# Feed-forward up and gate products: weights stationary and 256 tokens streaming, or tokens stationary and 512 weight columns streaming

## The edit

The slabs of a step no longer hold gate columns in one and up columns in the other: each holds half of the feature chunks, with 256 gate and 256 up columns beside each other. A unit is now a tile of 128 tokens: 24 products, each with a 128x128 tile of activations stationary and 512 weight columns streaming into a whole bank. SiLU and the multiplication give the hidden tile with tokens on the partitions; TensorE turns it by two 128x128 transposes into the gate half of the unit's own bank; ScalarE casts the high part from there and VectorE subtracts for the low part. The transposes stand between the units in the first step and inside the down products (after groups 3 and 7, in the last but one step after 1 and 4) in the others. The orders of ScalarE and VectorE are changed to match. The down products stay as they were.

```diff
     if k in ("gate", "up"):
-        return part(a["ffn_w_in"][s[1], s[2]], s[3], F if k == "up" else 0)
+        w, at = a["ffn_w_in"][s[1], s[2]][(k == "up") * D // 2:][:D // 2], s[3] * STEP
+        return rows(np.concatenate([w[:, at:at + STEP], w[:, F + at:F + at + STEP]], axis=1), KC // 2)
...
-            def part_product(u, i, j, k, f, w_part, v, n, start, stop):
-
-                wt = (hi_slab if w_part == "hi" else low_view)(i + j)
-                return nc.tensor.matmul(ps[:, u % 3, j * T1:j * T1 + n], wt[:, k, f * P:(f + 1) * P], v[:, k], start=start,
+            def up_product(u, i, k, w_part, v, start, stop):
+
+                wt = (hi_slab if w_part == "hi" else low_view)(i + k // 4, 4)
+                return nc.tensor.matmul(ps[:, u % 3, :], v[:, k, u % 2 * P:(u % 2 + 1) * P], wt[:, k % 4], start=start,
...
+            def up_unit(u, i):
+
+                if u >= 3:
+                    pe.wait_ge(s["hid_done"], u - 2)
+                for k in range(KC):
+                    if k % 4 == 0:
+                        pe.wait_ge(s["w_lo"], split_at[i + k // 4] + 1)
+                    up_product(u, i, k, "hi", hh_hi, k == 0, False)
+                    up_product(u, i, k, "lo", hh_hi, False, False)
+                    mm = up_product(u, i, k, "hi", hh_lo, False, k == KC - 1)
+                mm.then_inc(s["up_done"], 1)
...
+            def turn_hidden(u):
+
+                pe.wait_ge(s["hid_mul"], u + 1)
                 for f in range(2):
-                    for j in range(2):
-                        pe.wait_ge(s["w_lo"], split_at[i + j] + 1)
-                        for k in range(KC):
-                            mm = part_product(f, i, j, k, f, "lo", hh_hi, n, False, k == KC - 1)
-                    mm.then_inc(s["up_done"], 1)
-
-            def up_split(t, i, n, fs=range(2)):
-
-                for f in fs:
-                    u = 2 * t + f
-                    if u >= 3:
-                        pe.wait_ge(s["hid_done"], u - 2)
-                    for j in range(2):
-                        if f == 0:
-                            pe.wait_ge(s["w_lo"], split_at[i + j] + 1)
-                        hi, lo = hi_slab(i + j), low_view(i + j)
-                        cols = slice(f * P, (f + 1) * P)
-                        for k in range(KC):
-                            mm = thirds(ps[:, u % 3, j * T1:j * T1 + n], hi[:, k, cols], lo[:, k, cols], hh_hi[:, k],
-                                        hh_lo[:, k], k == 0, k == KC - 1)
-                    mm.then_inc(s["up_done"], 1)
+                    mm = nc.tensor.transpose(ps[:, u % 3, f * P:(f + 1) * P], hid[:, u // 2 % 2, u % 2, f * P:(f + 1) * P],
+                                             ident)
+                mm.then_inc(s["hid_turn"], 1)
 
             def down_split(q, t, i, n, a):
+
+                turns = {0: (), 1: (1, 4)}.get(FFN_STEPS - 1 - a, (3, 7))
...
                     mm.then_inc(s["y_done"], 1)
+                    if d in turns:
+                        turn_hidden(2 * t + 2 + turns.index(d))
                     if a == FFN_STEPS - 1:
...
-                            up_split(t + 1, slab, n)
+                            for tile in range(2):
+                                if a == 0:
+                                    turn_hidden(2 * t + tile)
+                                up_unit(2 * t + 2 + tile, slab)
                             slab += 2
                         down_split(q, t, slab, n, a)
...
+            def hidden_hi(u):
+
+                act.wait_ge(s["hid_turn"], u + 1)
+                nc.scalar.copy(hid_hi[:, u // 2 % 2, :, u % 2 * P:(u % 2 + 1) * P],
+                               ps[:, u % 3, 0:STEP].rearrange("p (f n) -> p f n", f=2)).then_inc(s["hid_cast"], 1)
...
+                    silu(2 * t)
+                    silu(2 * t + 1)
+                    hidden_hi(2 * t)
+                    for a in range(1, FFN_STEPS):
+                        t += 1
+                        for i in seq[2 + 3 * a:4 + 3 * a]:
+                            split_hi(i)
+                        if a == 1:
+                            hidden_hi(2 * t - 1)
+                        silu(2 * t)
+                        for i in seq[4 + 3 * a:5 + 3 * a]:
+                            split_hi(i)
+                        if first and a in (4, 6):
+                            rope_turn(a // 2 - 2)
+                        silu(2 * t + 1)
+                        hidden_hi(2 * t)
+                        hidden_hi(2 * t + 1)
+                    t += 1
...
-            def hidden_split(t, n):
-
-                for f in range(2):
-                    u = 2 * t + f
-                    v, v_hi = hid[:, t % 2, f, 0:n], hid_hi[:, t % 2, f]
-                    dve.wait_ge(s["silu_done"], u + 1)
-                    link(nc.vector.tensor_tensor(v, sil[:, f, 0:n], ps[:, u % 3, T1:T1 + n], ALU.mult))
-                    link(nc.vector.tensor_copy(v_hi, v))
-                    nc.vector.tensor_tensor(hid_lo[:, t % 2, f], v, v_hi.bitcast(F32), ALU.subtract)\
-                        .then_inc(s["hid_done"], 1)
+            def hidden_rows(u):
+
+                dve.wait_ge(s["silu_done"], u + 1)
+                nc.vector.tensor_tensor(hid[:, u // 2 % 2, u % 2, 0:STEP], sil[:, u % 2, 0:STEP], ps[:, u % 3, STEP:],
+                                        ALU.mult).then_inc(s["hid_mul"], 1)
+
+            def hidden_lo(u):
+
+                dve.wait_ge(s["hid_cast"], u + 1)
+                tile = slice(u % 2 * P, (u % 2 + 1) * P)
+                nc.vector.tensor_tensor(hid_lo[:, u // 2 % 2, :, tile], ps[:, u % 3, 0:STEP].rearrange("p (f n) -> p f n", f=2),
+                                        hid_hi[:, u // 2 % 2, :, tile].bitcast(F32), ALU.subtract).then_inc(s["hid_done"], 1)
...
-                    hidden_split(t, n)
+                    hidden_rows(2 * t)
+                    hidden_rows(2 * t + 1)
+                    hidden_lo(2 * t)
                     for a in range(FFN_STEPS):
-                        for i in seq[5 + 3 * a:8 + 3 * a]:
+                        for i in seq[5 + 3 * a:7 + 3 * a]:
+                            split_lo(i)
+                        if a == 0:
+                            hidden_lo(2 * t + 1)
+                        if a + 1 < FFN_STEPS:
+                            hidden_rows(2 * t + 2)
+                        for i in seq[7 + 3 * a:8 + 3 * a]:
                             split_lo(i)
                         if a + 1 < FFN_STEPS:
-                            hidden_split(t + 1, n)
+                            hidden_rows(2 * t + 3)
                         _, lo, hi = ada_share(st[1], st[2], a)
-                        for i in range(hi - lo):
-                            sum_slab(dve, slab_at[q] + share_slab(st[1], st[2], a) + i)
+                        sums = [slab_at[q] + share_slab(st[1], st[2], a) + i for i in range(hi - lo)]
+                        for i in sums[:1]:
+                            sum_slab(dve, i)
+                        if a + 1 < FFN_STEPS:
+                            hidden_lo(2 * t + 2)
+                        for i in sums[1:]:
+                            sum_slab(dve, i)
+                        if a + 1 < FFN_STEPS:
+                            hidden_lo(2 * t + 3)
                         if first and a in (2, 4):
```

More of the change, by code:

```diff
@@ L540, in build @@
             "h_hi", "h_lo", "hq_hi", "hq_lo",
-            "up_done", "silu_done", "hid_done", "y_done", "y_added", "aside_in", "proj_done", "proj_act",
+            "up_done", "silu_done", "hid_mul", "hid_turn", "hid_cast", "hid_done", "y_done", "y_added", "aside_in", "proj_done", "proj_act",
             "proj_dve", "rope_ready", "out_done", "pe_step", "act_step", "dve_step",
@@ L1707, in thirds, with up_first @@
                 return nc.tensor.matmul(out, w_lo, v_hi, start=False, stop=stop, skip_group_check=True)
-            def part_product(u, i, j, k, f, w_part, v, n, start, stop):
-                wt = (hi_slab if w_part == "hi" else low_view)(i + j)
-                return nc.tensor.matmul(ps[:, u % 3, j * T1:j * T1 + n], wt[:, k, f * P:(f + 1) * P], v[:, k], start=start,
+            def up_product(u, i, k, w_part, v, start, stop):
+                wt = (hi_slab if w_part == "hi" else low_view)(i + k // 4, 4)
+                return nc.tensor.matmul(ps[:, u % 3, :], v[:, k, u % 2 * P:(u % 2 + 1) * P], wt[:, k % 4], start=start,
                                         stop=stop, skip_group_check=True)
-            def up_first(t, i, n, h_at):
+            def up_first(t, i, h_at):
                 u = 2 * t
@@ L1722, in up_first @@
                     pe.wait_ge(s["h_hi"], h_at + k + 1)
-                    for j in range(2):
-                        part_product(u, i, j, k, 0, "hi", hh_hi, n, k == 0 and j == 0, False)
-                        part_product(u, i, j, k, 0, "lo", hh_hi, n, False, False)
+                    up_product(u, i, k, "hi", hh_hi, k == 0, False)
```

(63 more changed lines are left out.)

## The program it belongs to

```python
def swiglu(h, w_in, w_out):
    gate, up = jnp.split(h @ w_in, 2, axis=-1)
    return (jax.nn.silu(gate) * up) @ w_out
...
    for l in range(DEPTH):
        ...
        h = modulate(rms_norm(x, norm_g[l, 0]), mod[:, 0, 0], mod[:, 0, 1])
        x = x + 0.5 * mod[:, 0, 2][:, None, :] * swiglu(h, ffn_w_in[l, 0], ffn_w_out[l, 0])
        ...
        h = modulate(rms_norm(x, norm_g[l, 2]), mod[:, 2, 0], mod[:, 2, 1])
        x = x + 0.5 * mod[:, 2, 2][:, None, :] * swiglu(h, ffn_w_in[l, 1], ffn_w_out[l, 1])
```

## Baseline

| what | value |
|---|---|
| device time, median of 3 runs | 2698.15 us (2697.41 to 2698.31) |
| the profiled execution's own time | 2691.22 us |
| its span in the profile | 2689.4 us |
| PE busy | 2573.9 us, 96% of the span |
| DVE busy | 1397.7 us, 52% |
| ACT busy | 786.0 us, 29% |
| granted TensorE clock, mean | 0.981 of full speed |
| share of the span in the chain that ended last: PE, DMA, DVE, ACT | 81%, 10%, 4%, 2% |
| products of lines 1705, 1706 and 1707 in the profile | 2032 of each |

### Its profile

One profiled execution on the slowest core, in us unless ns is written; L12 is line 12 of the kernel. 1 busy time (PEld: TensorE's weight loads), 2 busy tenths in 40 slices (PEclk: granted clock), 3 DMA queues, 4 the chain that ended last, 5 costly groups with the idle time before them and its releaser, 6 DMA issues.

```text
span 2689.4 us, 45095 instructions
## 1 busy us (share of the span) xinstructions
PE 2573.9 (96%) x18906; PEld 1871.9 (70%) x18906; DVE 1397.7 (52%) x2794; ACT 786.0 (29%) x1496; POOL 0.2 (0%) x4
## 2 busy tenths in 40 slices
PE   7999989999999998999999999999999999999998
PEld 7999868999999877999766643333357884333333
DVE  7874874786784674764233414433354631344323
ACT  4341444344332353432243211111133331111110
POOL 0000000000000000000000000000000000000000
PEclk8999989999999998999899999999999999999999
DMA  9876311675776420554221499999982247999998
GB/s 372 309 277 273 146 49 64 265 299 204 287 294 235 173 79 3 219 220 188 79 95 63 184 419 427 427 427 427 428 338 81 106 168 323 428 428 427 427 428 347
DMA packets 72642, 701.53 MB, mean 261 GB/s; under 512 B 8816, under 2 KB 11504, under 8 KB 11760
## 3 DMA queue, kind: packets, MB, share of 16 engines
q1 hardware_dynamic: 72432, 698.54, 64.3%
HBM read 697.46 MB, written 1.05 MB: 260 GB/s over the span
## 4 chain that ended last, share of the span: by engine, by line
PE 81%; DMA 10%; DVE 4%; ACT 2%; issue 1%; SPq 0%; DVEq 0%; ACTq 0%
PE ps L1474 13%; DMA ring<-slabs 10%; PE ps L925 10%; PE ps L1707 9%; PE ps L1706 9%; PE ps L1705 9%; PE ps L1499 6%; PE ps L916 4%; PE ps L1514 4%; PE ps L1269 2%; PE ps L1684 1%; PE ps L1712 1%; PE ps L907 1%; PE ps L892 1%; PE ps L1436 1%
## 5 line engine op out<-in xcount | busy, mean ns | idle before, releaser
L1705 PE MATMUL ps<-arena_parts 128*128 128x256 f32 x2032 | 572.6, 282 | 0.0
L1706 PE MATMUL ps<-arena_parts 128*128 128x256 f32 x2032 | 571.0, 281 | 0.0
L1707 PE MATMUL ps<-arena_parts,ring_parts 128*128 128x256 f32 x2032 | 571.0, 281 | 0.0
L1707 PEld LDWEIGHTS ps<-arena_parts,ring_parts 128*128 128x128 f32 x2032 | 390.1, 192 | 0.0
L1706 PEld LDWEIGHTS ps<-arena_parts 128*128 128x128 f32 x2032 | 382.1, 188 | 0.2
L1705 PEld LDWEIGHTS ps<-arena_parts 128*128 128x128 f32 x2032 | 381.5, 188 | 0.2
L3476 DVE TENSOR_TENSOR ring_parts<-ring,arena_parts 128x2048 fp32r<-128x2048 f32 x140 | 319.2, 2291 | 111.5 <-ACT arena_parts L1900 110.9
L1900 ACT CAST arena_parts<-ring 128x2048 fp32r<-128x2048 f32 x140 | 265.7, 1906 | 299.7 <-DMA ring<-slabs 292.5
L925 PE MATMUL ps<-h,ring 128*128 128x256 f32 (+1 forms) x1152 | 265.9, 387 | 2.0 <-DVE h L3468 1.8
L1474 PE MATMUL ps<-ring,arena 128*64 128x512 f32 x1088 | 247.1, 597 | 16.9 <-DMA ring<-slabs 12.7
L3300 DVE TENSOR_TENSOR x<-ps,x 128x544 f32<-128x544 f32 x256 | 173.6, 720 | 163.8 <-PE ps L1514 110.7
(11 more groups left out here) (431 smaller groups left out, 2876.6 us busy)
## 6 DMA issues: line engine op xcount, KB each, us to landing
ring<-slabs SPq DMA_DIRECT2D x278, 1024.0 KB, 5.4
ring<-slabs SPq DMA_DIRECT2D x128, 2048.0 KB, 16.2
more<-slabs SPq DMA_DIRECT2D x60, 2048.0 KB, 16.2
more<-slabs SPq DMA_DIRECT2D x4, 1024.0 KB, 24.5
arena<-aside SPq DMA_DIRECT2D x2, 1024.0 KB, 13.6
h<-aside SPq DMA_DIRECT2D x2, 1024.0 KB, 7.8
x<-xT SPq DMA_DIRECT2D x1, 1024.0 KB, 5.7
outT<-x SPq DMA_DIRECT2D x4, 256.0 KB, 2.6
```

The costliest lines, as they stand in the source:

```text
L1705: nc.tensor.matmul(out, w_hi, v_hi, start=start, stop=False, skip_group_check=True)
L1706: nc.tensor.matmul(out, w_hi, v_lo, start=False, stop=False, skip_group_check=True)
L1707: return nc.tensor.matmul(out, w_lo, v_hi, start=False, stop=stop, skip_group_check=True)
```

## On the chip

The edit cost 0.71% of the run time.

| | before | after |
|---|---|---|
| device time, median of 5 runs | 2697.41 us (2690.23 to 2698.31) | 2714.38 us (2709.78 to 2720.25) |
| ratio, 95% interval | | 1.0071 (1.0057 to 1.0085) |
| the profiled execution's own time, its span | 2691.22, 2689.4 us | 2711.75, 2710.0 us |
| granted TensorE clock, mean of the span | 0.981 | 0.981 |

What follows compares the result with a forecast made beforehand. The prediction took TensorE to bound the feed-forward stages. Wider products (-22 us), transposes (+24) and waits (+2) summed to +4, so 2702 us, with a range of 2682 to 2720 us.

Steps and rivals of the forecast that it cites:

- the likeliest case: Whole kernel: 2702 us, no change that matters; the chance given for the same time was 0.38.
- TensorE sets the time in these stages: Feed-forward stages: TensorE is busy for all 40 us of two stretches, so only its own work and new waits count.
- The wider products free about 22 us: Up products: 2,112 of 512 columns replace 4,224 of 256, freeing 0.007 to 0.014 us each, 15 to 30 us.
- The two paces that it was sized from: 0.117 us for 64-column products, taken as the load's pace, and 0.221 us for a 512-column product in the expert stage.
- The transposes cost 24 to 32 us: TensorE in the feed-forward stages: 88 units with two transposes each, a pair at 0.27 to 0.36 us.
- 2 us of waits: Feed-forward stages: waits from the hidden tile's five steps on three engines, 2 us in all by estimate.
- the two places named: A stage's end, with only 2.1 us of products after the last transposes, and the first step's second tile behind two splits.
- The sum, -22 + 24 + 2 = +4: Whole kernel: gain of wider products, cost of transposes and waits add to +4 us, so 2702 us.
- its upper end: Strongest slower case: every turn stalls TensorE as the 0.36 us pair does, with more waits at later splits, 2718 us; slower 0.34.

## Review

### Why the prediction's range held and its likeliest case did not

The measured time was 2714.38 us, inside the forecast range of 2682 to 2720 us, but the likeliest case was 2702 us and no change that matters, and the kernel became slower by 0.71% (1.0057 to 1.0085), which had been given a chance of 0.34. The main cause is that the turn back costs TensorE more than the wider products free. 88 pairs of transposes take 0.22 us each, 19.4 us. The 2,112 wide products free only 0.0042 us each, 8.8 us: without the transposes a step with 48 of them took 16.76 us instead of 16.96. Some 7 us of waits come on top. With the transposes left out the kernel measured 2693.75 us, 0.9994 of before, and with each done twice 2742.54 us.

- **TensorE sets the time in these stages, and its own work is what counts: right.** It is busy for all 40 us of two mid-stage stretches before and after. A mid-stage step went from 16.96 to 17.18 or 17.29 us with the change, to 16.76 without transposes and to 17.61 or 17.73 with twice as many: it follows TensorE's work. VectorE's 31 us less of busy time bought nothing.
- **The wider products free about 22 us: this step failed.** It said that the old pace of 0.117 us looks like that of loading a 128x128 stationary tile, not of streaming, and took 0.221 to 0.228 us for a new product from another stage's. The new product took 0.231 us and the term was 8.8 us. With products of three widths 128 columns cost 0.111 us, 384 cost 0.173 and 512 cost 0.231. A floor of about 0.111 us with a new stationary tile each time is real, as the prediction had guessed, but the old products, at 0.1178 us, were not on it: 256 columns at 0.45 ns each are by estimate 0.115 us of streaming, so little was left for fewer loads to free. The Trainium skill, in "TensorE: Matmul & The Clock Gate", section "LDWEIGHTS (loading the stationary operand)", puts a load at columns / 1.2 ns, by estimate 107 ns for 128 columns. The 0.111 us is near that. The Trainium skill, in "TensorE: Matmul & The Clock Gate", section "Back-to-back issue gap", says that the spacing in a stream of loads and products is set by both. The two regimes here, a floor of 0.111 us and above it 0.45 ns a column, bear that out. The Trainium skill lists in that section 518 cycles for 512 columns as the gap of an isolated product, by estimate 0.216 us at 2.4 GHz. In the stream here it was 0.231 us, and the measurement decides.
- **The two paces that it was sized from were misread.** The products of only 64 columns that seemed to share the old pace of 0.117 us follow each other at 0.111 to 0.112 us in the trace of the kernel before; 0.117 was their mean up to the next group's start. The float32 products of the expert stage behind the 0.221 us, with only 64 stationary columns each, start in pairs, 0.007 us apart, a pair every 0.43 us. So 0.221 us was about half a pair's time and no pace of a product that follows another, as it does in the new up product.
- **The transposes cost 24 to 32 us: the right size of term, somewhat too large.** The pairs that it was read from, in an attention and an expert stage, were 0.27 and 0.36 us apart from the next work; here a pair costs 0.22 us, 19.4 us in all. Taken from whole steps, 17.18 or 17.29 us with two pairs against 16.76 without, it costs 0.21 to 0.27 us, some 20 us in all. The 0.22 us are twice the 0.11 us of one transpose, and doing them twice added 0.44 us to a step, so nothing of it hides.
- **2 us of waits: too small.** Of the two places named, the second tile behind two more weight splits was real but hidden behind a larger wait that the prediction did not name: in the first stage the first turn stands directly behind the start, and its tile behind the split of a fifth, late slab. TensorE idled for 4.79 us before it and then ran at a granted clock of 0.50, that is 1.2 GHz, for 3 us. The other place, a stage's end, showed in the second stage alone, with 2.65 us of idle time where before had 1.06: ScalarE and VectorE split the next stage's weights ahead of the residual additions. Moving the first stage's tile forward alone gave 2715.85 us, no gain, as the named wait then showed (3.15 us). Moving both, and one split at a stage's end, cut the four stages by 6.9 us, to a kernel at 1.0051 of before.
- **The sum, -22 + 24 + 2 = +4.** Measured in the four stages: -8.8 + 19.4 + 6.9 and 2.6 us more make the 20.1 us by which they grew. Of the 2.6 us, 1.6 are idle time of TensorE that stayed when the waits were taken out (2.6 us in the four stages against 1.1 before), and about 1 is what a pair costs above 0.22 us when it is taken from whole steps. The missing 13 us of gain were eased only by 5 us of cheaper transposes. That the range held is in part luck: its upper end stood for transposes that stall TensorE by 0.36 us a pair, which did not happen, while the gain (8.8 us, forecast 15 to 30), the transposes (19.4, forecast 24 to 32) and the waits (some 7 to 9, forecast 2) were all off.

What stays open: the two token-mixing stages, which the change leaves alone, took from 484.6 us (before) to 496.7 us (transposes doubled) in the profiles, longer at a lower granted clock, 0.96 to 0.93. With the transposes left out they took 493.3 us, 8.8 us more than before, which in that profile took up the 5.3 us by which the feed-forward stages were shorter. The part behind the fourth stage, as little touched, went the other way in the changed kernel, 1405.1 us against 1410.1 before. Whether the change has a part in that clock or it is chance was not tried. Nor was it tried why 256 columns took 0.1178 us, 2 to 3 ns more than the estimate for streaming.

### What to carry to other kernels

A wider stream pays only for what the narrow one loses per instruction: measure the pace at two widths, and see whether the narrow one sits on the floor that loading sets or merely near it, before halving the number of loads. A pace read from a merged line of a timeline wants a look at single starts: the last gap belongs to the next group, and products can start in pairs. Swapping which operand is stationary turns the output's layout, and on an engine that is never idle the transposes that turn it back are added in full. Whoever lengthens a tile's path through the programs of several engines should look at the first and last step, where other work no longer covers it; a wait removed at one place may show up at the next.

### What the runs showed of the hardware

A 4.79 us gap on TensorE was followed by 3 us at a granted clock of 0.50, in which a 512-column product took about 0.43 us instead of 0.231. A float32 transpose of 128x128 is recorded with some 0.27 us but costs 0.11 us among other products, the same as a product of 128 columns that needs a new stationary tile. In the expert stage of the kernel before, two float32 products of 512 columns with 64 stationary columns each, which write different halves of the PSUM partitions, start 0.007 us apart, and the next two follow 0.43 us after them.
